# Raw residual rows transposed, rstd applied behind the products, first loads and the tail cut into halves: one change to a four-layer trunk with experts

## What was changed

Six things change together.

1. x itself is transposed, not xn. The mean square and rstd are taken beside the products. In the token-major results rstd is the scale of the operation that reads PSUM; for the feature-major ones (pooling input, gate, keys, u) rstd is spread to a row by two matmuls with a diagonal matrix and VectorE multiplies by it. Queries' rstd is in the scale of the scores, and the up projection's in the residual add.
2. In layers 1 to 3 the transposes of block 0 stand inside the last unit of products of the layer before; in layers 2 and 3 those of block 1 stand inside the first products of block 0.
3. The residual add and the low halves alternate by block.
4. In the routing, xn with its gain is made on VectorE behind the ranks; one low half of an expert's weights is made in another place.
5. The first loads: the identity first, then x block 0, some parameters, a first weight unit of half the size, then x block 1.
6. The tail: the saved rows are fetched by GpSimd's queue and mixed into x at units 20, 23, 26 and 29 of the last round; the last unit's products and the scatter go by column halves.

```diff
+            sp.dma_start(cst[:, 0:P], t["consts"][:, 0:P]).then_inc(ident_in, 16)
             sp.dma_start(x[:, 0, :], x_dram[:, 0, :]).then_inc(x_in[0], 16)
-            sp.dma_start(x[:, 1, :], x_dram[:, 1, :]).then_inc(x_in[1], 16)
-            sp.dma_start(cst[:, 0:P], t["consts"][:, 0:P]).then_inc(ident_in, 16)
+            sp.dma_start(prm[:, 0:PRM_FIRST], t["params"][:, 0:PRM_FIRST]).then_inc(gains_in, 16)
...
+            def transpose_x(layer, c, b):
+                if layer:
+                    pe.wait_ge(x_ready, 4 * (layer - 1) + 2 * c + b + 1)
+                else:
+                    pe.wait_ge(x_in[c], 16)
+                for k in range(4 * b, 4 * b + 4):
+                    last = tr(turned(layer, c, k), x[:, c, k * P:(k + 1) * P], ident)
+                last.then_inc(xT_done, 1)
+            def spread_rstd(layer, bank):
+                pe.wait_ge(diag_ready, layer + 1)
+                for c in range(TC):
+                    last = mm(bank[:, c * P:(c + 1) * P], C("ones"), diag[:, c, :], start=True, stop=True)
+                last.then_inc(row_made, 1)
...
                 for k in range(2):
                     for half in range(2):
+                        if turn is not None and k:
+                            transpose_x(turn, 0, half)
                         ins = product(B[2 * c + half][:, :], chunk_of(k, c), ...)
...
             router = PR("router").rearrange("p (k e) -> p k e", k=KD)
-            transpose_x(3, 0)
-            transpose_x(3, 1)
             for c in range(TC):
                 for k in range(KD):
+                    pe.wait_ge(*((hT_act, 3 * TC * KD + 4 * c + k + 1) if k < 4 else (hT_dve, 3 * TC * KD + 4 * c + k - 3)))
+                    if c == 0 and k % 4 == 0:
+                        transpose_x(3, 1, k // 4)
...
             def scatter():
-                pe.wait_ge(y_ready, 2)
                 pe.wait_ge(place_ready, 1)
-                for c in range(TC):
-                    for half in range(2):
+                for half in range(2):
+                    pe.wait_ge(y_ready, half + 1)
+                    for c in range(TC):
...
+            def square(layer, c):
+                act.wait_ge(*((x_ready, 4 * (layer - 1) + 2 * c + 2) if layer else (x_in[c], 16)))
+                A(xn[:, c, :], x[:, c, :], ACT.Square, scale=D ** -0.5, accum_out=ms[:, layer, c, 0:1]).then_inc(msq_done, 1)
...
+            def by_rstd(out, bank):
+                return V.tensor_tensor(out, bank[:, :].rearrange("p (m t) -> p m t", m=2), rstd_row[:, :].unsqueeze(1).broadcast_to([P, 2, SEQ]), ALU.mult)
...
-            normalise(1, U_EVEN)
-            low_halves(1, "g_ffn0")
+            add_residual(1, U_EVEN, 0)
+            low_halves(1, "g_ffn0", 0)
+            add_residual(1, U_EVEN, 1)
+            low_halves(1, "g_ffn0", 1)
             resume_splits(U_EVEN)
+            rstd_diagonal(1)
...
+            for b in range(2):
...
+                dve.wait_ge(multiplied, U_ODD0 + 9 + b)
+                by_rstd(uT[:, 2 * b:2 * b + 2, :], B[b]).then_inc(u_scaled, 1)
...
-            split_to(U_DENSE)
+            rstd_both(3)
             dve.wait_ge(logits_done, 1)
-            chain(V.tensor_copy(lg[:, :, :], B[0][:, 0:TC * NE].rearrange("p (c e) -> p c e", c=TC)))
+            for c in range(TC):
+                last = V.tensor_scalar(lg[:, c, :], B[0][:, c * NE:(c + 1) * NE], rstd[:, 3, c:c + 1], None, ALU.mult)
+            chain(last)
...
             V.tensor_tensor(dv[:, :], v2[:, :], v1[:, :], ALU.subtract).then_inc(dv_ready, 1)
+            dve.wait_ge(g_row_in, 16)
+            for c in range(TC):
+                for half in range(2):
+                    cols = slice(half * 512, (half + 1) * 512)
+                    V.scalar_tensor_tensor(xn[:, c, cols], x[:, c, cols], rstd[:, 3, c:c + 1], g_row[:, cols], ALU.mult, ALU.mult).then_inc(hg_ready, 1)
             dve.wait_ge(pos_done, 1)
...
+                    if n in MIX_AT and final:
+                        mix_rows(MIX_AT.index(n) // 2, MIX_AT.index(n) % 2)
...
-            for c in range(TC):
-                dve.wait_ge(y_in[c], 16)
-                for which, w in enumerate((w1, w2)):
...
-                        V.scalar_tensor_tensor(x[:, c, cols], yin[c][:, which, cols], w[:, c:c + 1], x[:, c, cols], ALU.mult, ALU.add).then_inc(y_mixed, 1)
```

More of the change, by code:

```diff
@@ L53 @@
 FFS = FF // 256
-U_EVEN = 2 + 2 + 4
+U_LAT = 4
+U_OUT0 = U_LAT + 2
+U_EVEN = U_OUT0 + 4
+PRM_FIRST = 4 * KD + POOL_G + 2 + 1
 U_FFN = 3 * FFS
@@ L106 @@
 ROWS_AT = 3
+MIX_AT = (20, 23, 26, 29)
 def HT_AT(j):
@@ L366, in build @@
         w_in0, w_in1 = t["ev_w_in"], t["od_w_in"]
-        for half in range(2):
-            dense_units.append(rows_of(w_in0, half * 512, 4, A_W, A_W + LAT))
+        for part in range(U_LAT):
+            dense_units.append(rows_of(w_in0, part * 256, 2, A_W, A_W + LAT))
         for c in range(2):
@@ L623, in product, with tokens_major @@
                 return mm(out, a[1], b[0], start=False, stop=last)
[L625 to L636, removed]
-                    for c in range(TC):
-                        for k in range(4):
-                            kk = half * 4 + k
-                            pe.wait_ge(hT_dve, TC * KD * layer + 4 * (TC * half + c) + k + 1)
+            def transpose_x(layer, c, b):
[7 more added lines that the diff above has]
+            def spread_rstd(layer, bank):
+                pe.wait_ge(consts_in, 16)
+                pe.wait_ge(diag_ready, layer + 1)
+                for c in range(TC):
+                    last = mm(bank[:, c * P:(c + 1) * P], C("ones"), diag[:, c, :], start=True, stop=True)
+                last.then_inc(row_made, 1)
+            def tokens_major(layer, banks, width, nk, turn=False):
+                for part in range(KD // nk):
+                    w = take(nk, width)
+                    for c in range(TC):
+                        for k in range(nk):
+                            kk = part * nk + k
+                            if turn and part == 0 and c == 0 and k >= nk - 2:
+                                transpose_x(layer, 1, k - nk + 2)
+                            pe.wait_ge(hT_dve, TC * KD * layer + KD * c + kk + 1)
                             last = product(banks[c][:, 0:width], [h[:, kk, c * P:(c + 1) * P] for h in (hT_hi, hT_lo)], [v[:, k, :] for v in w],
@@ L653, in features_major, with to_width @@
                 last.then_inc(multiplied, 1)
-            def to_width(w, c, chunk_of, first, last):
+            def to_width(w, c, chunk_of, first, last, turn=None):
                 for k in range(2):
                     for half in range(2):
+                        if turn is not None and k:
+                            transpose_x(turn, 0, half)
                         ins = product(B[2 * c + half][:, :], chunk_of(k, c), [v[:, k, half * 512:(half + 1) * 512] for v in w],
@@ L661, in to_width, with back_to_width @@
                 return ins
-            def back_to_width(n, units, chunk_of):
+            def back_to_width(n, units, chunk_of, following=None):
                 w = take(2, D)
@@ L668, in back_to_width @@
                     ins.then_inc(c0_done, 1)
-                to_width(w, 1, chunk_of, n == 0, n == units - 1).then_inc(multiplied, 1)
+                to_width(w, 1, chunk_of, n == 0, n == units - 1, following).then_inc(multiplied, 1)
             def scores(c, q_of, k_of):
@@ L800, in _ @@
                     b = (step - 1) % 2
[L801 to L808, removed]
+                    back_to_width(step - 1, FFS, lambda k, c: [v[:, b, k * SEQ + c * P:k * SEQ + (c + 1) * P] for v in (hid_hi, hid_lo)],
+                                  2 if step == FFS else None)
+            tokens_major(2, (B[0], B[1]), 512, 4, True)
+            tokens_major(2, (B[2], B[3]), 512, 4)
+            features_major(2, B[4])
+            spread_rstd(2, B[7])
+            features_major(2, B[5])
+            features_major(2, B[6])
+            pe.wait_ge(row_ready, 3)
+            features_major(2, B[7])
             pe.wait_ge(vn_ready, 1)
@@ L908, in project_down @@
                         hi, lo = unit(n + part)
-                        for m in range(2):
+                        ending = final and j == JB - 1 and part
+                        steps = [(m, half) for half in range(2) for m in range(2)] if ending else [(m, half) for m in range(2) for half in range(2)]
+                        for m, half in steps:
                             f = 2 * part + m
[L911 to L915, removed]
+                            a = m * D + half * 512
+                            last = product(B[half][:, :], (ht_hi[:, j % 2, f, :], ht_lo[:, j % 2, f, :]), (hi[:, a:a + 512], lo[:, a:a + 512]),
+                                           j == 0 and f == 0, j == JB - 1 and f == 3)
+                            if ending and m:
+                                last.then_inc(y_made, 1)
+                        if not ending:
```

(144 more changed lines are left out.)

144 lines of the change are left out of this document (79 added, 65 removed).

## The program it belongs to

```python
def rms_norm(x, g):
    y = x * lax.rsqrt(jnp.mean(x * x, axis=-1, keepdims=True) + EPS)
    return y * g

h = rms_norm(x, ev_norm_mix);  x = x + even_mixer(h, ...)   # h @ w_in, pooling beside latent attention, @ w_out
h = rms_norm(x, ev_norm_ffn);  x = x + (silu(h @ w_gate) * (h @ w_up)) @ w_down          # FF = 2816
h = rms_norm(x, od_norm_mix);  x = x + odd_mixer(h, ...)    # h @ w_in, q k v, gelu(u), gelu(gv), attention, gating, @ w_out
h = rms_norm(x, od_norm_ffn)
logits = h @ router                                          # top 2 of 8, softmax of the two
x = x + sum_e gate[:, e] * ((silu(h @ wg[e]) * (h @ wu[e])) @ wd[e])                      # 3584 wide each
out = rms_norm(x, final_norm)
```

## Baseline

| what | value |
| --- | --- |
| median of 3 runs | 1387.72 us (1384.82 to 1389.05) |
| profiled execution: its own time, its span | 1390.56 us, 1388.7 us |
| mean granted TensorE clock | 0.984 |
| busy: PE, DVE, ACT, POOL | 97%, 79%, 66%, 8% |
| chain that ended last: PE, DVE, ACT, POOL | 91%, 4%, 3%, 1% |
| end of the even mixer, first product of the dense SwiGLU | 95.1 us, 101.15 us |
| end of the dense SwiGLU, first product of the odd mixer | 292.5 us, 297.8 us |
| end of the odd mixer's products, first product of an expert | 398.4 us, 422.83 us |
| end of the last expert product, end of the span | 1374.6 us, 1388.7 us |

### One profiled run, no edit

How to read it: one execution, slowest core, us unless ns; L and a number is a source line. 1 busy time by engine, 2 the same in 40 slices (tenths; PEclk the granted TensorE clock), 3 DMA queues, 4 the chain that set the end, 5 groups by cost and what they waited for, 6 DMA issues and landing times.

```text
span 1388.7 us, 18562 instructions
## 1 busy us (share of the span) xinstructions
PE 1347.4 (97%) x6822; PEld 1143.3 (82%) x6822; DVE 1091.6 (79%) x845; ACT 917.3 (66%) x806; POOL 104.8 (8%) x97
## 2 busy tenths in 40 slices
PE   7889999999989999999999999999999999999996
PEld 7679899979878888888888888888888888888885
DVE  5744644457658988989898888898889889888888
ACT  6454334464555777777777777777777777777774
POOL 0210200010126200000000000000000000000000
PEclk9989999999979999999999999999999999999998
DMA  9325655545088999999999999999999999999993
GB/s 362 108 92 168 234 185 190 188 145 173 1 297 319 383 385 367 392 385 364 383 367 398 373 384 389 349 389 387 376 371 382 384 368 387 382 378 372 370 377 122
DMA packets 194314, 431.33 MB, mean 311 GB/s; under 512 B 6880, under 2 KB 38752, under 8 KB 194144
## 3 DMA queue, kind: packets, MB, share of 16 engines
q1 hardware_dynamic: 191248, 419.74, 82.8%
q0 software_dynamic: 3024, 11.01, 2.0%
HBM read 422.34 MB, written 8.39 MB: 310 GB/s over the span
## 4 chain that ended last, share of the span: by engine, by line
PE 91%; DVE 4%; ACT 3%; POOL 1%; issue 1%; DMA 0%; SPq 0%; DVEq 0%; ACTq 0%; POOLq 0%
PE bank L621 29%; PE bank L623 29%; PE bank L622 29%; PE bank L922 2%; PE bank L702 1%; DVE dw_lo L1209 1%; ACT dw_hi L983 1%; ACT xn L995 1%; POOL win L506 1%; PE bank L836 0%; DMA raw<-in_ev_w_in 0%; ACT S L1029 0%; PE bank L869 0%; DVE x L1546 0%; PE bank L630 0%
## 5 line engine op out<-in xcount | busy, mean ns | idle before, releaser
L1511 DVE TENSOR_TENSOR wlo<-raw,whi 128x2048 fp32r<-128x2048 f32 x286 | 653.8, 2291 | 98.6 <-ACT whi L1154 97.5
L1154 ACT ACTIVATE whi<-raw 128x2048 fp32r<-128x2048 f32 x286 | 547.9, 1918 | 142.4 <-PE bank L623 142.4
L621 PE MATMUL bank<-whi,xe_hi 128*128 128x512 f32 x896 | 354.2, 395 | 0.1
L623 PE MATMUL bank<-whi,xe_lo 128*128 128x512 f32 x896 | 349.8, 390 | 0.0
L622 PE MATMUL bank<-wlo,xe_hi 128*128 128x512 f32 x896 | 349.0, 390 | 0.0
L1209 DVE TENSOR_TENSOR dw_lo<-raw,dw_hi 128x2048 fp32r<-128x2048 f32 (+1 forms) x53 | 125.3, 2366 | 111.6 <-ACT dw_hi L983 111.5
L621 PEld LDWEIGHTS bank<-whi,xe_hi 128*128 128x128 f32 x896 | 168.3, 188 | 36.2 <-DVE wlo L1511 2.8
L623 PEld LDWEIGHTS bank<-whi,xe_lo 128*128 128x128 f32 x896 | 168.1, 188 | 35.7
L622 PEld LDWEIGHTS bank<-wlo,xe_hi 128*128 128x128 f32 x896 | 168.4, 188 | 33.8
L621 PE MATMUL bank<-whi,ht_hi 128*128 128x512 f32 x448 | 176.4, 394 | 0.0
L622 PE MATMUL bank<-wlo,ht_hi 128*128 128x512 f32 x448 | 174.6, 390 | 0.0
(11 more groups left out here) (253 smaller groups left out, 1311.3 us busy)
## 6 DMA issues: line engine op xcount, KB each, us to landing
raw<-in_od_moe_w_up SPq DMA_DIRECT2D x104, 1024.0 KB, 7.7
raw<-in_od_moe_w_down SPq DMA_DIRECT2D x96, 1024.0 KB, 7.3
raw<-in_od_moe_w_gate SPq DMA_DIRECT2D x88, 1024.0 KB, 7.4
raw_more<-in_od_moe_w_gate SPq DMA_DIRECT2D x24, 1024.0 KB, 7.4
raw_more<-in_od_moe_w_down SPq DMA_DIRECT2D x16, 1024.0 KB, 7.2
raw<-in_ev_ffn_w_gate SPq DMA_DIRECT2D x11, 1024.0 KB, 5.2
raw<-in_ev_ffn_w_up SPq DMA_DIRECT2D x11, 1024.0 KB, 5.2
raw<-in_ev_ffn_w_down SPq DMA_DIRECT2D x11, 1024.0 KB, 4.9
```

The source lines that it names most:

```text
L621: mm(out, a[0], b[0], start=first, stop=False)
L623: return mm(out, a[1], b[0], start=False, stop=last)
L1154: A(whi[:, n % SPLIT, :], raw_of(U_DENSE + n), ACT.Copy).then_inc(hi_ready, 1)
L1511: V.tensor_tensor(wlo[:, n % SPLIT, :], raw_of(U_DENSE + n), whi[:, n % SPLIT, :].bitcast(F32), ALU.subtract).then_inc(lo_ready, 1)
```

## A guess before measuring

TensorE was taken as the limit in expert rounds and layer middles, unchanged; gains lay at layer starts and tail. Terms -3 + 0.5 - 3 + 0.7 + 2 - 4.5 = -7.3 us gave about 1381 us, 8 in 10 between 1375 and 1387.

## Measured

Change in run time: +0.76%.

The changed kernel takes 1396.91 us (median of 7 runs, 1394.6 to 1404.64) against 1387.72 us before (now also 7 runs, 1384.82 to 1390.93). The ratio is 1.0076, with a 95% interval of 1.0055 to 1.0097: it became slower by about 9 us where 7 us less had been forecast. The profiled execution took 1400.87 us, with a span of 1399.0 us and a mean granted clock of 0.983 (before: 0.984).

What follows compares the result with a forecast made beforehand.

Steps and rivals of the forecast that it cites:

- First product 3 us earlier and the kernel with it: Kernel start: with x0 and a half unit first, the first product comes near 9.5 us instead of 12.54, -3 us.
- Dense SwiGLU: no change, and 0.5 us for the three spreads: Dense SwiGLU: first product still needs block 1 and the moved transposes stay on TensorE, 0; three spreads of rstd, +0.5 us.
- Odd mixer 3 us shorter, gelu 0.7 us later: Odd mixer: block 0's products start at once, -2 us, perhaps -1 from less half clock; multiply ahead of gelu, +0.7 us.
- Routing 2 us longer: Routing: logits start beside block 1's add, -2.7 us; VectorE's xn (2.6) and third low half (2.2) precede expert products; +2 net.
- Tail 4.5 us shorter: Tail: mixing that held y_lo moves into the last round, and column halves overlap copy, scatter and add, -4.5 us.
- It ends slower if VectorE passes the mixing on to TensorE, the saved rows delay the last weights by 5.6 us and routing grows by 5 us.: Slower case, in the expert rounds, last weights and routing: about 1393 us; chance of over 0.3% slower 0.09.

## Looking back

### Why the prediction was wrong

The forecast was 7 us less; the kernel took 9 us more (1396.9 against 1387.7 us). The main cause is the order of work on VectorE and ScalarE: with the same work in another order at five places, and nothing taken out, the kernel took 1385.9 us, 11.0 us less than the changed one and 0.23% less than the kernel before (ratio 0.9977, interval 0.9964 to 0.9990). The rival, that the added spreads and multiplies by rstd make the loss, would have left most of it in place, as they were all still there. The half clock is no rival apart: part of it came with the waits, as behind the wait for the latents below, and part varies between runs. At the same mean granted clock of 0.986 the changed kernel took 1396.9 us, the reordered one 1388.2 and the kernel before 1387.7 to 1390.2, so order is worth about 8.7 us at equal clock.

- *First product 3 us earlier and the kernel with it.* This step failed, and it is the first of two large ones. The first product did come at 10.57 us instead of 12.54, but the products over features, behind the four half units, began at 23.55 against 23.09 us: TensorE waited 2.0 us for block 1 of x, which landed late, and 2.0 us for a low half of weights right ahead of those products (before 0.2 us). The prediction went no further into the even mixer. There a 2.2 us low half of weights had come to stand on VectorE in front of the transposed latents, for which TensorE waited 2.9 us instead of 1.0, and the products behind that wait took 6.85 us instead of 5.43 (granted clock 0.60 there, before 1.00). The first scores were masked at 58.9 instead of 54.3 us. With that low half put behind the latents the wait fell to 1.0 us and the products took 5.43 us again.
- *Dense SwiGLU: no change, and 0.5 us for the three spreads.* That the first product comes no earlier was right: from the first scores to it the kernel took 46.4 us (46.9 before). The spreads were mis-sized: one of the three took 0.60 us of matmuls, where 0.5 us had been put for all. The larger miss is where the spread stands. The first gate results need the row, which TensorE made only behind the up unit; TensorE then waited 1.7 us, and the stage took 193.2 us instead of 188.1. With the spread behind the gate unit it took 188.7 to 189.7 us in three runs. About 1.5 us of the 5 is a longer run at the half clock at the stage's start, 6.1 us against 3.2, each costing half its length, and about 1.7 us another such run of some 3.5 us near 165 us (granted clock 0.93 from 160 to 185 us), behind a wait of 2.6 us for a low half that the kernel before also had, there with the full clock behind it.
- *Odd mixer 3 us shorter, gelu 0.7 us later.* Block 0's products did start at once, after a wait of 0.5 us, and the mean granted clock of the stage rose from 0.95 to 0.98. But ScalarE and VectorE split the second weight unit only behind block 1's rows, and TensorE stood 1.9 us for it. Up to the gelu of u the stage took 70.5 us instead of 69.9, with the 0.7 us multiply in it as forecast. With the split ahead of those rows it took 68.3, and 70.5 to 71.8 in every kernel without that move.
- *Routing 2 us longer.* Near in the sum (+1.7), partly by luck: the logits gained 3.8 us instead of 2.7, and the way from there to the first expert product grew by 5.5 us instead of 4.8. The two pieces named were right, xn (2.7 us) and the third low half (2.3 us). Both could have stood in the 3.6 us for which VectorE waited for the logits: there, the way from the first transposes to the first expert product fell from 27.6 to 23.4 us. Two parts were missed: 1.3 us of picks held up beside GpSimd, and, counted in the expert rounds (+1.1 us, forecast 0), 3.4 us of expert products at the half clock behind a wait of 3.4 us.
- *Tail 4.5 us shorter.* The mechanism was right, y_lo's wait fell from 3.1 to 0.2 us, but the term was mis-sized: the last round and tail together gave 2.4 us. From the last product on it was 3.5 us; the mixing inside the round gave 1.1 us back, as TensorE's weight loads waited 2.1 us for low halves there instead of 0.5. With the mixing alone put back behind the round the last stretch was only 1.0 us longer.
- *It ends slower if VectorE passes the mixing on to TensorE, the saved rows delay the last weights by 5.6 us and routing grows by 5 us.* The size, 1393 us, was near, but by luck, as the places were not: the mixing cost TensorE 1.1 us, routing grew by 1.7, and with the mixing moved out, the rows still fetched, the last round was as long as before (130.1 us), so the rows delayed nothing.

What stays open: the reordered kernel still reaches the first scores at 57.1 us, before 54.3. Of these 2.8 us 2.7 lie ahead of the transposes of the latents (37.4 against 34.7 us), so in the first loads, their half units and the first spread and multiplies; how they share it is not shown, as no run undid the loads alone.

### What to carry to other kernels

When work moves between engines, read each receiving engine's queue as a list: for every piece that stays, ask what now stands in front of it and who waits for it, through the whole stage and not only at the boundary that the change aims at. An engine with 20% of idle time can still hold up the bottleneck several times over, and the cure may be a move of one line into one of its own waits. A result that is scaled late needs its scale at the first reader; place the matmuls that make it by that reader.

### What the runs showed of the hardware

How long TensorE runs at the half clock varies between executions of one kernel, by as much as this change was to gain. The seven runs of the changed kernel go from 1394.6 us at a mean granted clock of 0.988 to 1404.6 us at 0.980; the stage from the first scores to the SwiGLU took 43.2 to 48.0 us in the profiles of seven kernels whose code there is the same (46.4 us in the changed kernel). The Trainium skill, TensorE: Matmul & The Clock Gate, Part 1: The HAM clock gate, states that the number of matmuls at the low clock at a kernel's start differs from run to run of one kernel; these runs agree, and show it for later stages too. Here the length of such a stage in a single execution was therefore good to about 5 us, and what repeats over several runs, or shows as a wait, weighs more.

VectorE and GpSimd can hold each other up. In the even mixer of the changed kernel GpSimd's first pooling operation ran beside a low half of weights on VectorE (37.14 to 39.43 us) and took 3.96 us. With that low half alone put behind the latents it took 1.99 us, as in the kernel before. GpSimd's timelines, first the changed kernel, then that run:

```profile
37.31 3.96 POOL L518 TENSOR_TENSOR win<-apad 128x1084 f32<-128x1084 f32 x1 [36.24 <-DVE apad L1319]
```

```profile
37.16 1.99 POOL L518 TENSOR_TENSOR win<-apad 128x1084 f32<-128x1084 f32 x1 [36.09 <-DVE apad L1319]
```

In the changed kernel it ended 1.84 us behind the low half (41.27 against 39.43 us), about where it would end had it begun with the low half's end.

Two 128x128 comparisons on VectorE took 1.80 us in the changed kernel and 0.48 us where GpSimd had nothing beside them. In VectorE's timeline of the kernel with the work in another order at five places:

```profile
415.19 0.48 DVE L1591 TENSOR_SCALAR pick<-cst,slot_of 128x128 f32<-128x128 f32 x2
```

The slow one of the two ran from 423.8 to 425.37 us, beside a DMA issue of GpSimd (0.56 us from 423.77 us) and a memset (0.97 us, to 425.29 us), and ended just behind the memset. The Trainium skill, SBUF — State Buffer, section SBUF: two separate sides, states that VectorE and GpSimd share one pair of ports, which a GpSimd operation, or one of VectorE in a two-port mode or with two SBUF inputs against a GpSimd operation that reads SBUF, holds for its whole length, so that the other fully blocks. Both cases agree with that; for the comparisons it is not shown which of GpSimd's two pieces held them, as no run moved either alone.
